# The weight splitting of the recurrent mixer moved from ScalarE and VectorE to GpSimd

## The edit

The 20 projection pieces and the 10 gate pieces of the recurrent mixer are marked POOLED instead of 1, so `act_split` and `dve_split` pass over them. GpSimd's program gets a call that splits them, in stream order, behind its part of the second attention block; that part ends with a wait for the block's end. The output projection's pieces keep the old way.

```diff
--- before.py
+++ after.py
@@ -643,14 +643,14 @@
 
     def recur(self, m):
         nm = ("rx", m)
-        self.linear(nm, [(("lru_in", 10 + m, 0, 1024, 1), list(range(8)))])
+        self.linear(nm, [(("lru_in", 10 + m, 0, 1024, POOLED), list(range(8)))])
         self.tmp.take((nm, "pa"))
         self.pairs.release(nm, (nm, "pa"))
         self.tmp.take((nm, "xc"))
         self.tmp.release((nm, "pa"), (nm, "xc"))
         yield
         yield
-        self.chunk(("gw", m), 0, ("gate_w", m, 0, 256, 1))
+        self.chunk(("gw", m), 0, ("gate_w", m, 0, 256, POOLED))
         self.pairs.take(("gw", m))
         self.pairs.release(("gw", m), ("rgate", m), ("igate", m))
         self.tmp.release((nm, "xc"), ("i1", m))
@@ -670,7 +670,7 @@
         in_turn([self.recur(m) for m in range(10)])
         for m in range(10):
             nm = ("ry", m)
-            self.linear(nm, [(("lru_in", m, 0, 1024, 1), list(range(8)))])
+            self.linear(nm, [(("lru_in", m, 0, 1024, POOLED), list(range(8)))])
             if m in (0, 1, 3, 5, 7):
                 g = (m + 1) // 2
                 self.scans([2 * g, 2 * g + 1])
@@ -3022,6 +3022,7 @@
             pool_begin(pool)
             pool_mix(pool, 0)
             pool_mix(pool, 1)
+            pool_weights(pool, P.wj[("ry", 9), 0])
             pool_nsa(pool)
 
         def sync_program(sp):
```

## What the kernel has to compute

```python
def rglru_mixer(x, w_in, conv_w, conv_b, gate_w, gate_b, a_param, w_out):
    B, S, _ = x.shape                       # S = 512, LRU_WIDTH = 1280, LRU_BLOCKS = 10
    y_br, x_br = jnp.split(x @ w_in, 2, axis=-1)
    y_br = jax.nn.gelu(y_br)
    xc = causal_dwconv(x_br, conv_w, conv_b)
    xb = xc.reshape(B, S, LRU_BLOCKS, LRU_BLOCK_W)
    g = jnp.einsum('bsnc,gncd->gbsnd', xb, gate_w).reshape(2, B, S, LRU_WIDTH)
    g = jax.nn.sigmoid(g.astype(jnp.float32) + gate_b.astype(jnp.float32)[:, None, None, :])
    r_gate, i_gate = g[0], g[1]
    log_a = -LRU_C * r_gate * jax.nn.softplus(-a_param.astype(jnp.float32))
    a = jnp.exp(log_a)
    mult = jnp.sqrt(-jnp.expm1(2.0 * log_a))
    bterm = mult * i_gate * xc.astype(jnp.float32)
    ...
    _, h = lax.associative_scan(combine, (a, bterm), axis=1)
    return (h.astype(x.dtype) * y_br) @ w_out
```

## Baseline

| | us |
|---|---|
| median of 3 runs | 3331.74 (3331.03 to 3333.11) |
| the profiled execution's own time | 3333.11 |
| its span in the profile | 3331.3 |
| PE (TensorE matmul) busy | 3118.7 (94%) |
| DVE (VectorE) busy | 1844.4 (55%) |
| ACT (ScalarE) busy | 1312.1 (39%) |
| POOL (GpSimd) busy | 305.7 (9%) |

### One profiled run, no edit

How to read it: one execution, slowest core, us unless ns; L and a number is a source line. 1 busy time by engine, 2 the same in 40 slices (tenths; PEclk the granted TensorE clock), 3 DMA queues, 4 the chain that set the end, 5 groups by cost and what they waited for, 6 DMA issues and landing times.

```text
span 3331.3 us, 36699 instructions
## 1 busy us (share of the span) xinstructions
PE 3118.7 (94%) x14684; PEld 2435.6 (73%) x14684; DVE 1844.4 (55%) x2896; ACT 1312.1 (39%) x2023; POOL 305.7 (9%) x217
## 2 busy tenths in 40 slices
PE   8998999989999988899889898999999889999998
PEld 5876877877788566667667676788777776788876
DVE  5877694454333676673434586566425662366622
ACT  3344524334442344532444365322224556422221
POOL 0011131300000011102220000000003210000000
PEclk9999999999999999999999999999999989999999
DMA  5221142310011322123102122332322310133331
GB/s 201 70 70 64 39 121 76 113 61 26 20 45 53 125 76 70 54 79 103 32 29 66 58 88 77 99 95 95 95 89 85 108 36 1 62 97 95 95 92 61
DMA packets 78729, 251.48 MB, mean 75 GB/s; under 512 B 9120, under 2 KB 11168, under 8 KB 78560
## 3 DMA queue, kind: packets, MB, share of 16 engines
q1 hardware_dynamic: 72672, 227.91, 22.0%
q0 software_dynamic: 5024, 18.09, 1.8%
q10 hardware_dynamic: 864, 3.15, 0.2%
HBM read 247.01 MB, written 2.10 MB: 75 GB/s over the span
## 4 chain that ended last, share of the span: by engine, by line
PE 42%; DVE 5%; ACT 5%; issue 1%; DMA 0%; DVEq 0%; ACTq 0%; SPq 0%
PE PS L1086 29%; PE PS L1608 3%; PE PS L2554 2%; PE PS L2655 1%; PE PS L1110 1%; PE PS L1731 1%; PE PS L2632 1%; DVE U L2419 1%; ACT WH L1035 1%; PE PS L2633 1%; PE PS L2614 0%; DVE WL L1045 0%; PE PS L2576 0%; PE PS L2615 0%; ACT PS L2708 0%
## 5 line engine op out<-in xcount | busy, mean ns | idle before, releaser
L1045 DVE TENSOR_TENSOR WL<-RAW,WH 128x1024 fp32r<-128x1024 f32 (+3 forms) x372 | 429.8, 1156 | 527.1 <-ACT WH L1035 526.3
L1035 ACT ACTIVATE WH<-RAW 128x1024 fp32r<-128x1024 f32 (+4 forms) x425 | 407.9, 964 | 454.7 <-PE PS L1086 359.3
L1608 PE MATMUL PS<-Hh,WH 128*128 128x512 f32 x1376 | 530.7, 386 | 22.6 <-DVE WL L1045 8.8
L1608 PE MATMUL PS<-Hl,WH 128*128 128x512 f32 x1376 | 496.3, 361 | 0.0
L1608 PE MATMUL PS<-Hh,WL 128*128 128x512 f32 x1376 | 495.1, 360 | 0.0
L1086 PE MATMUL PS<-XH,WH 128*128 128x512 f32 x928 | 372.8, 402 | 21.0 <-DVE WL L1045 14.0
L1086 PE MATMUL PS<-XL,WH 128*128 128x512 f32 x928 | 369.2, 398 | 0.0
L1086 PE MATMUL PS<-XH,WL 128*128 128x512 f32 x928 | 369.1, 398 | 0.0
L1608 PEld LDWEIGHTS PS<-Hh,WH 128*128 128x128 f32 x1376 | 267.8, 195 | 87.2 <-issue 32.4
L1608 PEld LDWEIGHTS PS<-Hl,WH 128*128 128x128 f32 x1376 | 267.4, 194 | 47.8 <-issue 9.2
L1608 PEld LDWEIGHTS PS<-Hh,WL 128*128 128x128 f32 x1376 | 266.6, 194 | 40.4
(11 more groups left out here) (376 smaller groups left out, 5445.3 us busy)
## 6 DMA issues: line engine op xcount, KB each, us to landing
RAW<-in_w_in SPq DMA_DIRECT2D x124, 512.0 KB, 3.6
RAW<-in_ffn_in SPq DMA_DIRECT2D x96, 512.0 KB, 3.6
RAW<-in_ffn_out SPq DMA_DIRECT2D x48, 512.0 KB, 3.5
RAW<-in_w_ada SPq DMA_DIRECT2D x32, 384.0 KB, 3.5
RAW<-in_nsa_in SPq DMA_DIRECT2D x21, 512.0 KB, 3.2
RAW<-in_lru_in SPq DMA_DIRECT2D x20, 512.0 KB, 3.7
MW<-in_w_ada SPq DMA_DIRECT2D x32, 256.0 KB, 9.2
BS<-in_bs POOLq DMA_DIRECT2D x16, 512.0 KB, 3.9
```

What stands on the lines that cost most here:

```text
L1035: act.activation(WH[half[j]][:, 0:n], RAW[j % NRAW][:, 0:n], ACT.Copy).then_inc(*did("act_whi", ("whi", j)))
L1045: dve.tensor_tensor(WL[half[j]][:, 0:n], RAW[j % NRAW][:, 0:n], WH[half[j]][:, 0:n].bitcast(F32), ALU.subtract).then_inc(*did("dve_wlo", ( ...
L1608: mm = pe.matmul(ps[:, c:c + w_], wt[:, 128 * k:128 * k + 128], x[:, a:a + w_], start=(k == 0 and q == 0), stop=(k == n - 1 and q == 2))
```

## A guess before measuring

VectorE and ScalarE, interleaving weight splits with a serial chain, were taken to bound the recurrent mixer. At most 23 us to win, less 5 us left over, gave 18 us: 3331.7 - 18 = 3314 us, range 3308 to 3323 us.

## On the chip

Run time went up by 0.77%.

The changed kernel takes 3352.85 us (median of 5, 3350.75 to 3360.0) against 3331.03 us of the kernel before, measured beside it: 1.0077 times as long, interval 1.0059 to 1.0094. It was forecast to be 18 us faster and is slower, by 22 us of the medians (3352.85 - 3331.03) or 26 us by the ratio (0.77% of 3331). The profiled execution took 3351.67 us, its span 3349.9 us.

A forecast was written before the change was run, and what follows sets the result against it.

The forecast's parts named there:

- What sets the pace: Recurrent mixer: the order of work on VectorE and ScalarE, splits interleaved with a serial chain, sets the pace, not TensorE.
- GpSimd is fast enough and off the path: Recurrent mixer weights: GpSimd needs 3.4 us a piece against TensorE's 5.8 us; three buffers let it run ahead.
- Its work costs the others nothing: Recurrent mixer: nearly all of 52 us leaves VectorE and ScalarE; no loss on them from GpSimd's work was counted.
- The sum: Recurrent mixer: at most about 23 us to win, less 5 us for what remains, gives 18 us won.
- The named way to the other side: Mixer weights: GpSimd slows beside busy VectorE to 6.8 us a piece, some 8 us lost, 3340 us; slower: 0.03.
- The 8 us of that forecast: Mixer: loss if twenty pieces each cost 1 us more than TensorE's 5.8 us and the first piece is late.
- the 23 us that could be won: Mixer's two halves, 150 us: 523 matmuls at the following stretch's rate need 127 us, so about 23 us at most.
- The first pieces: Mixer's start: first pieces start only after the previous stage; 5 us covers them, convolution and gates wait, and scan chain.

## Afterwards

### Why the prediction was wrong

**What sets the pace: right.** The prediction said that in the recurrent mixer TensorE is not the limit, but the serial chain on VectorE and ScalarE with the weight splits in it, and that taking the splits off is worth some 18 us. With GpSimd filling the buffers with zeros in the same order and for about as long, but reading nothing, the kernel took 3311.21 us, 0.9952 of the kernel before (0.9936 to 0.9969), 16 us less.

**GpSimd is fast enough and off the path: right for what it delivers.** A piece took it 1.18 + 2.73 = 3.9 us against the 5.8 us of TensorE's work on one, and none of TensorE's waits in the stage of the changed kernel names GpSimd.

**Its work costs the others nothing: wrong, and this is the step that failed.** The sum had a term for what leaves VectorE and none for what GpSimd's work does to the rest of VectorE's. While GpSimd reads SBUF, VectorE's next instruction with two SBUF inputs stands until GpSimd is through: 41 such instructions of 512 columns began inside a cast or subtraction of GpSimd in this stage, and each ended 0.54 to 0.65 us after it, whenever it had begun. The convolution steps went from 752 to 1476 ns, and VectorE was busy 52.9 us longer than its remaining instructions had taken, on the path that sets the stage's end. That is the main cause of the loss. Replacing only the subtraction on GpSimd by writes of about the same length brought the convolution steps back to 799 ns and the kernel to 3318.53 us, 0.9974 of the kernel before instead of 1.0077: 34 us for 35.4 us less of VectorE's busy time. And the kernel before, with subtractions on GpSimd that serve nobody, became 1.0064 times as long.

| what GpSimd does on the mixer's weights | lengthening of VectorE, us | ratio to the kernel before |
|---|---|---|
| cast and subtraction (the change) | 52.9 | 1.0077 (1.0059 to 1.0094) |
| cast and fills of about the subtraction's length | 17.5 | 0.9974 (0.9963 to 0.9985) |
| fills alone | 7.1 | 0.9952 (0.9936 to 0.9969) |

The lengthening is VectorE's busy time less 1816.4 us, the kernel before without the moved subtractions. From the last row to the first, 45.8 us of it cost 1.25%, 42 us. Less the 16 us that the removal gives, those 42 us are the measured loss of some 26 us.

**The named way to the other side: the wrong direction.** The prediction feared that GpSimd slows beside VectorE, to 6.8 us a piece, and put 0.03 on a slower kernel. GpSimd did slow a little (2.38 to 2.73 us for the subtraction), and no matmul waited for it. The 8 us of that forecast do not come out of its own terms either: twenty pieces at 1 us more are 20 us against the 23 us that could be won, and 5 us for the first pieces leave 2 us lost. It is VectorE that slows beside GpSimd, and VectorE is the engine on the path.

**The first pieces: five us left for them and other ends, too little.** The three pieces that GpSimd now splits while VectorE computes the norm turned three pairs of short steps from 2.3 us into 8.75 us, so 6.5 us went before the first matmul: TensorE waited 12.6 us for it instead of 6.1. That is a quarter of the loss of some 26 us.

**What could have been read beforehand.** The trace of the kernel before holds the effect in the second attention block, where GpSimd already splits weights. Its timelines, GpSimd and VectorE:

```profile
1590.25 2.72 POOL L1054 TENSOR_TENSOR WL<-RAW,WH 128x1024 fp32r<-128x1024 f32 x1
```

```profile
1590.63 3.14 DVE L2013 TENSOR_TENSOR KB<-T,KA 64x768 fp32r<-64x768 f32 x1
1593.81 0.69 DVE L2013 TENSOR_TENSOR QA<-T,QA 64x512 fp32r<-64x512 f32 x1
1594.52 0.95 DVE L2013 TENSOR_TENSOR KB<-T,KA 64x768 fp32r<-64x768 f32 x1
```

The same instruction takes 3.14 us when it starts inside GpSimd's subtraction and 0.95 us four microseconds later. GpSimd ends at 1592.97 us and the held instruction at 1593.77, 0.80 us behind, which is about its own undisturbed length. What that cost there no run shows. The price of GpSimd was read off its own durations alone.

The Trainium skill states the mechanism on its page "SBUF — State Buffer", section "Who interferes with whom": "A DVE instruction with two SBUF inputs contends with a GpSimd instruction that reads SBUF, not with one that only writes it". The traces agree: 1476 ns beside reads, 752 ns beside fills, against 752 ns alone. The same section of the Trainium skill counts `tensor_scalar`, the operation of the one-input scalar steps, among those that can be held for another reason, a mode that uses both ports. The traces agree in that these steps are held beside fills too, 546 to 880 ns; that this mode is the reason no run here shows.

What stays open: in the run with the subtraction alone on GpSimd, 1.0039, the shares of held instructions and of late delivery (22.7 us of TensorE's waits) were not separated. And no run took away only the three early pieces, so their 6.5 us are read from the trace; with fills alone on GpSimd the three pairs took 0.75 or 0.76 us each again.

### What to carry to other kernels

An idle GpSimd is not a free place for elementwise work: count every microsecond in which it reads SBUF as one in which VectorE's two-input and scalar steps may stand, and subtract that from what is won. Where VectorE's chain sets the pace, work moved to GpSimd can cost more than it weighed on VectorE: here 28.0 us of it left VectorE and 52.9 us of standing came in its place. Before such a move, look in the trace for one form of instruction on VectorE with two durations, and see what GpSimd did at the longer ones.

### What the runs showed of the hardware

- A held VectorE instruction appears in the profile as a long one and not as idle time: busy time rose by 52.9 us with no instruction added, so a higher busy share here was waiting.
- Either side can be held. A subtraction of VectorE that began 0.01 us behind GpSimd's took its usual 1.22 us while GpSimd's stretched from 1.90 to 2.98 us; a scalar step that came 1.4 us after GpSimd's start waited until 0.29 us after its end (1.88 instead of 0.55 us).
- Fills by GpSimd left every VectorE instruction with two SBUF inputs at its old duration (752, 692 and 1224 ns) and lengthened the one-input scalar steps (546 to 880 and 480 to 759 ns). Scalar steps that read PSUM kept 0.75 us a pair beside a subtraction of GpSimd.
- The instruction that is held is the one that happens to come next: with GpSimd started by TensorE's release of a buffer it was above all the convolution steps (752 to 1476 ns), with GpSimd started by ScalarE's cast they kept 752 ns, and the scalar step ahead of them (546 to 1482 ns) and the product behind the scans (675 to 1185 ns) were held.
